# Loading, normalising and turning the first four tiles beside the modulation, and three PSUM banks each for the projection and the delta rule

### What does this kernel compute?

```python
def reference(x, c, w_ada, ...):                       # one layer; x is (8, 2048, 1024) float32
    mod = (silu(c) @ w_ada + b_ada)[:, None, :]
    sh_m, sc_m, g_m, sh_f, sc_f, g_f = split(mod, 6)   # 6 vectors of 1024
    h = rmsnorm(x, pre_mix_norm_w) * (1.0 + sc_m) + sh_m
    y = token_mixer(h, ...)
    x = x + g_m * rmsnorm(y, post_mix_norm_w)
    h = rmsnorm(x, pre_ffn_norm_w) * (1.0 + sc_f) + sh_f
    y = square(relu(h @ w_ff1)) @ w_ff2                # 1024 -> 4096 -> 1024
    return x + g_f * rmsnorm(y, post_ffn_norm_w)

def token_mixer(h, w_in, ...):
    qkv, z, a, b, s_b, s_c, s_h = split(h @ w_in)      # 3592 columns
    q, k, v = silu(causal_depthwise_conv(qkv))         # 4 heads of 128; q, k are then l2-normalised
    o = gated_delta_rule_chunked(q, k, v, g(a), sigmoid(b))   # chunk after chunk, a state per head
    y_sc = s_b * causal_depthwise_conv(s_c * s_h)
    return concat(rmsnorm(o) * silu(z), y_sc) @ w_out
```

### Which lines change?

It does five things. The first four tiles of `x` are asked for ahead of most constants. The modulation's first 2,048 columns are loaded by rows (256 rows and all 2,048 columns per piece) in place of column blocks (1,024 rows and 512 columns), and one PSUM bank holds the sums over the four pieces. Tiles 2 and 3 have row buffers of their own (`ACC`), and the second pair is turned into banks 3 and 4, so that all four tiles are normalised and turned ahead of the last modulation piece. In `order_a`, the first group's steps are laid out anew (13 ticks where there were 22), and the second group's `ln` steps begin at tick 6 of the first round where it was 2. The projection's ring has 3 banks, and the delta rule 3 where it had 4, which also changes the order of its steps.

```diff
@@ -38,7 +38,7 @@
 NSET = 3
-NPD = 4
+NPD = 3
@@ -237,10 +237,15 @@
-    ln_group(0, 0, 3)
-    tk.now += 22
...
     loads = [("load", 8 + i, 0, 0) for i in range(3)]
+    for t in range(GT):
+        for k in range(3):
+            tk.put(1, 2 * t + k, ("ln", t, 0, k))
+    for p in range(2):
+        tk.put(1, 10, ("ht", p, 0, 0))
+        tk.put(0, 12, ("ht", p, 0, 1))
+    tk.now += 13
@@ -259,7 +264,7 @@
         if r + 1 < NGR:
-            ln_group(r + 1, 2, 6 if r > 0 else 3)
+            ln_group(r + 1, 2 if r > 0 else 6, 6 if r > 0 else 3)
@@ -346,8 +351,8 @@
-T0_USE = [(_s[0], _s[1]) for _s in OA if (_s[0] == "ht" and _s[3] == 0) or (_s[0] == "dn" and _s[3] == 24) or (_s[0] == "lnb" and _s[3] == 7 and _s[1] % 2 == 0)]
-T1_USE = [(_s[0], _s[1]) for _s in OA if (_s[0] == "ht" and _s[3] == 0) or (_s[0] == "dn" and _s[3] == 2) or (_s[0] == "lnb" and _s[3] == 7 and _s[1] % 2 == 0)]
+T0_USE = [(_s[0], _s[1]) for _s in OA if (_s[0] == "ht" and _s[3] == 0 and _s[1] != 1) or (_s[0] == "dn" and _s[3] == 24) or (_s[0] == "lnb" and _s[3] == 7 and _s[1] % 2 == 0)]
+T1_USE = [(_s[0], _s[1]) for _s in OA if (_s[0] == "ht" and _s[3] == 0 and _s[1] != 1) or (_s[0] == "dn" and _s[3] == 2) or (_s[0] == "lnb" and _s[3] == 7 and _s[1] % 2 == 0)]
@@ -420,7 +425,7 @@
         ptbs = [t[:, :] for t in ptbs]
-        PD = pbanks[2:6]
+        PD = pbanks[3:6]
@@ -455,7 +460,7 @@
         bst = Arena(BS_BASE, 2048).alloc(2048, F32)
-        wst = [R3[:, i * 4096:(i + 1) * 4096].rearrange("p (k n) -> p k n", k=8) for i in range(4)]
+        wst = [R3[:, i * 4096:(i + 1) * 4096].rearrange("p (k n) -> p k n", k=2) for i in range(4)]
@@ -511,6 +516,14 @@
+        def xn_of(t):
+            return ACC[t % 2].bitcast(BF16) if t in (2, 3) else XN[t % 2]
+        def turned(p, side):
+            return pbanks[3 + side].bitcast(BF16) if p == 1 else ptbs[side]
@@ -612,7 +625,7 @@
         def ring_bank(kind, idx, part):
-            return pbanks[RING[(kind, idx, part)] % 2]
+            return pbanks[RING[(kind, idx, part)] % 3]
@@ -685,10 +698,10 @@
                 n = RING[(kind, idx, part)]
-                if n - 2 < 4:
-                    pe.wait_ge(ada_dve, ada_after[n - 2])
-                    return pbanks[n % 2]
-                was, j, at = RING_USER[n - 2]
+                if n - 3 < 4:
+                    pe.wait_ge(ada_dve, ada_after[3])
+                    return pbanks[n % 3]
+                was, j, at = RING_USER[n - 3]
@@ -701,14 +714,11 @@
                     pe.wait_ge(sm_act, SM_AT[(was, j)])
-                return pbanks[n % 2]
+                return pbanks[n % 3]
...
             def ada(j, ps):
-                stg = wst[j] if j < 4 else wst2[j % 2]
-                if j < 4:
-                    pe.wait_ge(wst_in[j], 16)
-                else:
-                    pe.wait_ge(wst2_in[j % 2], 16 * (j // 2 - 1))
+                stg = wst2[j % 2]
+                pe.wait_ge(wst2_in[j % 2], 16 * (j // 2 - 1))
@@ -744,24 +754,34 @@
+            def ada_first(kp):
+                pe.wait_ge(wst_in[kp], 16)
+                for fb in range(16):
+                    for k in range(2):
+                        i = pe.matmul(pbanks[0][:, fb:fb + 1], lhsT=wst[kp][:, k, fb * 128:(fb + 1) * 128], rhs=cactb[:, 2 * kp + k:2 * kp + k + 1],
+                                      start=(kp == 0 and fb == 0 and k == 0), stop=(kp == 3 and k == 1), skip_group_check=True)
+                i.then_inc(ring_pe, 1)
...
             pe.wait_ge(cact_dve, 13)
-            for j in range(4):
-                if j >= 2:
-                    pe.wait_ge(ada_dve, ada_after[j - 2])
-                ada(j, pbanks[j % 2])
+            for kp in range(3):
+                ada_first(kp)
...
                     pe.wait_ge(ln_act, 4 * idx + 4)
-                    t_free(T0_USE, T0_USE.index(("ht", idx)), True)
-                    t_free(T1_USE, T1_USE.index(("ht", idx)), False)
+                    if idx != 1:
+                        t_free(T0_USE, T0_USE.index(("ht", idx)), True)
+                        t_free(T1_USE, T1_USE.index(("ht", idx)), False)
...
                             at = (kc % 4) * 256 + a * 128
-                            i = pe.transpose(ptbs[kc // 4][:, at:at + 128], XN[a][:, kc * 128:(kc + 1) * 128], ident)
+                            i = pe.transpose(turned(idx, kc // 4)[:, at:at + 128], xn_of(2 * idx + a)[:, kc * 128:(kc + 1) * 128], ident)
...
                     i.then_inc(ht_pe, 1)
+                    if idx == 1:
+                        ada_first(3)
@@ -998,10 +1018,10 @@
                 if kind == "ln":
-                    sc, xn = SCOL[idx % 4], XN[idx % 2]
+                    sc, xn = SCOL[idx % 4], xn_of(idx)
...
                         x_landed(act, idx)
-                        if idx >= 2:
+                        if idx >= 4:
@@ -1015,7 +1035,7 @@
                     for kc in range(4):
-                        act.activation(out=hTs[g][:, kc, idx % 2 * 256:(idx % 2 + 1) * 256], in_=ptbs[0][:, kc * 256:(kc + 1) * 256], func=AF.Identity,
+                        act.activation(out=hTs[g][:, kc, idx % 2 * 256:(idx % 2 + 1) * 256], in_=turned(idx, 0)[:, kc * 256:(kc + 1) * 256], func=AF.Identity,
@@ -1168,7 +1188,7 @@
                 had = ada_after[j] - ADA_INC[vec]
-                dve.wait_ge(ring_pe, j + 1 if j < 4 else ring_done("ada", j, 0))
+                dve.wait_ge(ring_pe, 4 if j < 4 else ring_done("ada", j, 0))
@@ -1221,7 +1241,7 @@
             for j in range(4):
-                ada(j, pbanks[j % 2])
+                ada(j, pbanks[0][:, 4 * j:4 * j + 4])
@@ -1232,7 +1252,7 @@
                     for kc in range(4, 8):
-                        dve.tensor_scalar(out=hTs[g][:, kc, idx % 2 * 256:(idx % 2 + 1) * 256], in0=ptbs[1][:, (kc - 4) * 256:(kc - 3) * 256],
+                        dve.tensor_scalar(out=hTs[g][:, kc, idx % 2 * 256:(idx % 2 + 1) * 256], in0=turned(idx, 1)[:, (kc - 4) * 256:(kc - 3) * 256],
@@ -1397,7 +1417,7 @@
             for j in range(4):
-                pool.dma_start(out=wst[j], in_=wada_d[:, :, j * 512:(j + 1) * 512]).then_inc(wst_in[j], 16)
+                pool.dma_start(out=wst[j], in_=wada_d[:, 2 * j:2 * j + 2, 0:2048]).then_inc(wst_in[j], 16)
@@ -1412,11 +1432,7 @@
             pool.memset(Sbf, 0.0).then_inc(s_set, 1)
-            pool.wait_ge(const_in[4], 16)
-            pool.tensor_copy(out=bias8[:, 0:4], in_=dtb).then_inc(coef_pool, 1)
-            pool.wait_ge(cact_dve, 1)
-            pool.tensor_copy(out=coef8[:, 0:4], in_=negA).then_inc(coef_pool, 1)
-            pool.wait_ge(coef_pool, 7)
+            pool.wait_ge(coef_pool, 5)
@@ -1471,6 +1487,12 @@
                     if step == 0:
+                        if idx == 0:
+                            pool.wait_ge(const_in[4], 16)
+                            pool.tensor_copy(out=bias8[:, 0:4], in_=dtb).then_inc(coef_pool, 1)
+                            pool.wait_ge(cact_dve, 1)
+                            pool.tensor_copy(out=coef8[:, 0:4], in_=negA).then_inc(coef_pool, 1)
+                            pool.wait_ge(coef_pool, 7)
@@ -1580,11 +1602,11 @@
-            for i in (6, 5, 9, 10, 11, 0):
+            for i in (6, 5):
...
                 load_x(t, xe_in[t // 2])
-            for i in (7, 4, 1, 3, 8, 2):
+            for i in (0, 9, 10, 11, 7, 4, 1, 3, 8, 2):
```

### What does the profiler show before the change?

The page is one execution under the profiler, slowest core; times in us unless marked ns, Lnnn a source line. Parts: engine busy times, 40 slices in busy tenths (PEclk is TensorE's granted clock), DMA queues, the critical chain, the costliest instruction groups (busy, mean ns, idle before and its releaser), DMA issues.

```text
span 1092.1 us, 21853 instructions; the slowest of 8 cores (1081.1 to 1092.1 us)
## 1 busy us (share of the span) xinstructions
PE 890.9 (82%) x7024; PEld 555.6 (51%) x7024; DVE 568.5 (52%) x1030; ACT 476.7 (44%) x1115; POOL 210.3 (19%) x481
## 2 busy tenths in 40 slices
PE   0166687786787887779878899999999999999996
PEld 0132354443443544445544566666665666666663
DVE  1057578674785776776674333535353534333323
ACT  1266466744766554555556323233323232232311
POOL 5022333421223122242321100101000000000000
PEclk9998789997898998999979999999999999999998
DMA  9999447336001002221960870202020201001000
GB/s 172 181 184 149 59 87 126 49 79 90 28 21 39 2 2 40 40 40 14 156 104 2 145 126 1 78 1 78 2 77 2 79 1 59 20 34 45 1 40 38
DMA packets 45324, 67.90 MB, mean 62 GB/s; under 512 B 4000, under 2 KB 33824, under 8 KB 45216
## 3 DMA queue, kind: packets, MB, share of 16 engines
q0 software_dynamic: 35424, 38.82, 25.2%
q1 hardware_dynamic: 9792, 27.70, 7.6%
HBM read 96.93 MB, written 8.39 MB: 96 GB/s over the span
## 4 chain that ended last, share of the span: by engine, by line
PE 62%; issue 11%; DVE 9%; ACT 9%; DMA 5%; POOL 3%; DVEq 1%; ACTq 0%; POOLq 0%
PE pb L954 21%; PE pb L973 15%; PE pb L790 12%; PE pb L802 4%; DMA arena<-w_ada 3%; DVE arena L1250 2%; DMA arena<-w_out 2%; ACT arena L991 1%; ACT arena L988 1%; ACT arena L1035 1%; DVE arena L1355 1%; POOL arena L1426 1%; PE pb L839 1%; ACT arena L1018 1%; PE ptb L744 1%
## 5 line engine op out<-in xcount | busy, mean ns | idle before, releaser
L790 PE MATMUL pb<-arena 128*128 128x512 bf16 x896 | 247.1, 408 | 38.8 <-ACT arena L1035 24.2
L954 PE MATMUL pb<-arena 128*128 128x256 bf16 x2048 | 228.6, 273 | 1.8 <-DVE arena L1299 1.8
L973 PE MATMUL pb<-arena 128*128 128x512 bf16 x1024 | 228.4, 379 | 0.0
L954 PEld LDWEIGHTS pb<-arena 128*128 128x128 bf16 x2048 | 200.3, 98 | 31.8 <-issue 2.2
L1137 ACT ACTIVATE arena<-pb 128x512 f32<-128x512 f32 x128 | 76.4, 597 | 258.1 <-PE pb L954 240.0
L1379 DVE TENSOR_TENSOR arena<-arena 128x512 bf16<-128x512 f32 x128 | 87.6, 691 | 175.6 <-ACT arena L1137 175.6
L973 PEld LDWEIGHTS pb<-arena 128*128 128x128 bf16 x1024 | 99.6, 98 | 110.9
L790 PEld LDWEIGHTS pb<-arena 128*128 128x128 bf16 x896 | 80.7, 102 | 116.3 <-issue 64.7
L1250 DVE SCALAR_TENSOR_TENSOR arena<-arena 128x512 f32<-128x512 f32 x144 | 108.8, 764 | 33.0 <-ACT arena L1035 24.6
L1424 POOL TENSOR_SCALAR arena<-arena 128x1 f32<-128x1 f32 x64 | 14.6, 229 | 483.4 <-DVE arena L1387 193.2
L802 PE MATMUL pb<-arena 128*128 128x512 bf16 x256 | 71.6, 414 | 9.1 <-DVE arena L1295 6.3
(11 more groups left out here) (165 smaller groups left out, 1209.7 us busy)
## 6 DMA issues: line engine op xcount, KB each, us to landing
arena<-x SPq DMA_DIRECT2D x32, 512.0 KB, 4.6
arena<-w_ff POOLq DMA_DIRECT2D x16, 1024.0 KB, 18.2
arena<-w_ada POOLq DMA_DIRECT2D x12, 1024.0 KB, 16.3
out<-arena SPq DMA_DIRECT2D x16, 512.0 KB, 2.6
arena<-w_in POOLq DMA_DIRECT2D x7, 1024.0 KB, 72.7
arena<-w_out POOLq DMA_DIRECT2D x2, 1024.0 KB, 15.4
arena<-b_ada SPq DMA_DIRECT2D x4, 256.0 KB, 8.4
arena<-w_post SPq DMA_DIRECT2D x2, 256.0 KB, 13.0
```

The costliest lines, as they stand in the source:

```text
L790: i = pe.matmul(ps, lhsT=lhsT, rhs=rhs, start=(kc == 0), stop=(kc == 7))
L954: i = pe.matmul(pbanks[n % 2][:, j * 256:(j + 1) * 256], lhsT=w[:, kc, c0:c0 + 128], rhs=yT[:, kc, g * 256:(g + 1) * 256], start=(kc == 0) ...
L973: i = pe.matmul(pbanks[2 + 2 * t + nh], lhsT=hidT[b % 2][:, f, t * 128:(t + 1) * 128], rhs=ff2_s[:, fc, nh * 512:(nh + 1) * 512], start=(f ...
```

### How long did it take before?

| | before |
|---|---|
| median of 3 runs (lowest to highest) | 1093.27 us (1092.79 to 1093.44) |
| the profiled execution's own time | 1094.21 us |
| its span on the slowest core (core 4) | 1092.1 us |
| spans of the eight cores | 1081.1 to 1092.1 us |
| TensorE matmul / VectorE / ScalarE / GpSimd busy | 82% / 52% / 44% / 19% of the span |
| TensorE matmul busy from 60 to 116 us | 32.45 of 56.00 us |
| TensorE matmul busy from 300 to 400 us | 81.77 of 100.00 us |
| TensorE matmul busy from 600 to 1085 us | 465.73 of 485.00 us |

### Did it help?

Change in run time: -1.0%.

| | before | after |
|---|---|---|
| median | 1093.36 us (1092.79 to 1095.13, 4 runs) | 1082.42 us (1079.79 to 1086.27, 4 runs) |
| ratio to before, 95% interval | | 0.9900 [0.9864, 0.9936] |
| span of the slowest core in the profiled execution | 1092.1 us (core 4) | 1078.9 us (core 0) |
| TensorE matmul busy, share of the span | 890.9 us, 82% | 884.5 us, 82% |

The kernel became 1.0% faster, 10.9 us by the medians. Executions in which one die ran at a lower granted clock (1104 to 1198 us) are left out of all ratios of this document.

The account below looks back on a forecast made before the run. The prediction took a serial stretch behind the modulation weights to bound the kernel's start. From 1093.3 us it took 8 (start), 1 (load) and 5 (third bank), added 4 (lost bank), and gave 1083 us, range 1074 to 1091.

Parts of the forecast that it names:

- earlier start of the projection, with the faster load: Kernel start: first projection matmul at 51.5 us, 8 us earlier; longer runs in the w_ada load add an estimated 1 us.
- third bank of the projection: Between the start and the MLP, TensorE waits 24.2 us for ScalarE to free a projection bank; another saves about 5 us.
- fourth bank of the delta rule lost: Delta rule: longest wait, 17.9 us, is for data and other waits are short, so the loss is about 4 us.
- The serial stretch behind the modulation weights: Kernel start: second tile pair is normalised only after the last modulation matmuls at 42.65 us; first projection matmul at 59.75.
- The faster load of the modulation weights: Kernel start: longer runs in the w_ada load may bring the projection's start forward, by an estimated 1 us.
- The step that failed first: Kernel start: a w_in piece takes about 8.7 us, the first lands near 51.3; first projection matmul at 51.5, 8 us earlier.
- The second step that failed: After the projection's start: nothing seen absorbs the 8 us gain, as the pieces of w_in stay ahead of VectorE.
- The mis-sized term: Projection banks: of 24.2 us waits, half fall in the first group, paced by VectorE and ScalarE; about 5 us saved.
- the matmul behind VectorE's mask as the sign (2.2 us): Delta rule, line 889: a short wait of 2.2 us, read as showing that losing a bank costs about 4 us.
- The way to the slower side that the forecast named: Delta rule: eviction stalls over 1 us in each of 16 chunks, plus new-order waits, cost 15 us: 1096 us; slower, chance 0.08.
- The second part of that way: Delta rule: the new order of steps adds waits; together with the eviction stalls this costs 15 us, ending at 1096 us.

### Why the prediction came out right, though each of its terms was off

The main cause of the measured outcome is the third PSUM bank of the projection. Adding it alone, with the same start, the same order and three banks for the delta rule, moved the time from 1.0040 to 0.9900 of the kernel before: 15.3 us. The delta rule's lost bank took 5.9 us of that back. The whole rearrangement of the start, which the forecast took for the main gain, gave 1.5 us (ratio 0.9986 [0.9971, 1.0001] with the old banks). The forecast was 1083 us, the measured median 1082.42. That the sum agreed to 1 us is luck: each of its terms was off, and the errors cancelled. The three measured terms are the steps from one kernel to the next, so that they add up by construction.

| term | forecast | measured |
|---|---|---|
| earlier start of the projection, with the faster load | -9 us | -1.5 us |
| third bank of the projection | -5 us | -15.3 us |
| fourth bank of the delta rule lost | +4 us | +5.9 us |
| sum | -10 us | -10.9 us |

**The serial stretch behind the modulation weights was taken away as forecast.** All four tiles were ready early, and the gates came 12.5 us sooner, at 46.3 us (medians of the eight cores), ahead of the 49 us or so that the forecast allowed for. The faster load of the modulation weights, an estimate of 1 us with no row behind it, was not run alone; their last piece landed 2.8 us sooner, with the first four tiles of `x` asked for earlier at the same time.

**The step that failed first: that the first piece of `w_in` lands near 51 us, so that the projection begins 8 us earlier.** It was had by dividing a wait of 26.2 us for three pieces into three equal parts, counted from 42.6 us. That wait began later, at 44.8 us, and the pieces did not come evenly: in the kernel before, on the profiled core, the last modulation piece landed at 42.5 us and the three at 53.7, 63.0 and 71.0. The first took 11 us, while the `x` of tiles 4 to 7 landed beside it (51 to 59 us). In the changed kernel it came later still, at 56.9 us on the profiled core: TensorE waited 9.2 us for it, and over the eight cores the projection began only 2.9 us earlier than before (medians, 59.8 and 56.9 us). What kept it back was that `x`, asked for just as the piece's turn came: with `x` asked for only behind the piece, the piece landed at 50.1 us and the projection began at 50.4 us. Why it came later than before (medians, 54.2 and 56.5 us), with the modulation weights there sooner, is open; what the constants that moved behind `x` add was not tried.

**The second step that failed: that nothing afterwards absorbs an earlier start.** With the new start and the old banks, the projection began 3.4 us earlier, the second group's gates came 4.6 us earlier, the MLP 2.7 us, and the time was only 1.5 us shorter, with no change just inside its interval. With three banks each and `x` later, a projection that began 10.0 us earlier than with the old start brought 5.5 us. In these two kernels the median core of an execution ended 7.7 us earlier (1079.9 and 1072.2 us, medians of the runs), but the metric is the slowest core. In the profiled execution with `x` later, the eight cores took 133.7 to 139.7 us for the second group's stretch, with the same matmuls, at granted clocks of 0.96 to 0.90, and the three cores at 0.94 or more had the three shortest spans. So cores with a lower granted clock hold the metric back; how much of the missing gain that is, and whether the earlier start brought it about, is open.

**The mis-sized term: that a third bank saves about 5 us, since VectorE and ScalarE set the pace of the first group anyway.** The row read for it, 24.2 us for ScalarE at the projection's line, was only part of the ring's waits. The same ring is filled at the lines of the gates, the sums of squares, the modulation and the output projection, and is waited for behind VectorE too: the waits for a bank of it were 14.0 us in the first group and 43.9 us in the three later ones. In the first group, VectorE and ScalarE did not set the pace alone: adding the third bank alone shortened the stretch from the first projection matmul to the second group's gates from 54.2 to 50.1 us. Nor is such a wait worth its full length: with the third bank added alone, the waits at the ring's lines in the three later groups fell from 47.1 to 14.5 us, and nearly two thirds of that came back as waits for the delta rule's data and banks (43.7 to 64.6 us), which the in-order TensorE now reaches sooner. From the first projection matmul to the MLP the time fell from 559.8 to 542.1 us (all medians of the eight cores).

**The delta rule's lost bank was sized nearly right, by the right mechanism but from the wrong line.** The forecast took the matmul behind VectorE's mask as the sign (2.2 us), and that row is a wait for data. The new waits came mostly at the next matmul, where the bank to be filled is still being evicted by ScalarE or VectorE for another chunk: at that line, on core 0, the waits for the bank were 0.4 us with four banks and 23.6 us with three in the changed kernel. The way to the slower side that the forecast named, stalls on delta-rule evictions by over 1 us in each of the 16 chunks, did happen: with the bank taken away and two banks for the projection, all such waits grew from 1.0 to 31.1 us (medians of the eight cores), nearly 2 us a chunk. But the loss cost only 5.9 us, some 0.4 us a chunk, because TensorE then waited less for data. The second part of that way, that the new order of steps adds waits, did not hold: with that order on four banks the time was 0.9997 [0.9985, 1.0009] of before, and the waits for the bank were back at 1.0 us.

### What carries over to other kernels?

Where an in-order engine fills a ring of banks, add up the waits for a bank at every line that fills the ring, by whatever engine ended them, and leave out the waits for data at these lines, before sizing another bank; then look at which other waits the engine will reach sooner, since here nearly two thirds of the waits that the third bank saved came back as those of the delta rule. The same holds for a bank that is taken away: 30 us of new waits cost 6. A prologue that is no longer held by compute can be held by the next transfer, as here: see when that transfer lands and which loads run beside it, and ask for the one that the next matmul needs first. When parts of a change pull in different directions, run each alone: here a sum that was right to 1 us had its largest term wrong by 7.5 us and another by 10. Where the metric is the slowest of eight cores, look at the median core as well.

### What did the runs show of the hardware that was not expected?

The granted clock of the mixer's stretches moved the matmul time by several us between kernels that issue the same work. In the third group's stretch (gates to gates) on core 0, the kernel with the new start and 2 banks for the projection and 4 for the delta rule, and then that with 2 and 3, show (the columns are the stretch, its length, busy us of TensorE matmul, weight load, VectorE, ScalarE and GpSimd, granted clock, DMA share, GB/s):

```profile
249.70:381.00 131.30, 104.01 (x895) 58.62 (x892) 92.31 (x172) 82.28 (x218) 31.82 (x84) 0.91 0.12 30
```

```profile
253.50:383.30 129.80, 99.89 (x898) 57.69 (x896) 92.46 (x174) 83.68 (x219) 32.76 (x84) 0.96 0.11 28
```

The matmul time is 4.1 us less at a clock of 0.96 than at 0.91, and on this core the stretch is 1.5 us shorter in the kernel that is slower as a whole. Over the eight cores the medians are 104.5 us of matmuls at 0.90 against 100.5 at 0.95, but the stretch is 1.0 us longer in the second kernel (131.6 and 132.6 us), as TensorE waits more in it. In the second group's stretch it is the other way round: 106.7 us at 0.92 against 109.7 at 0.91. These means lie between the clock's two levels, 1.2 and 2.4 GHz: most of the stretch ran at 2.4.

The cores of one execution differ as much. With `x` later and three banks each, the second group's stretch on core 0 and on core 3:

```profile
101.30:241.00 139.70, 107.97 (x1068) 66.09 (x1069) 98.32 (x180) 82.71 (x206) 45.15 (x98) 0.90 0.58 91
104.20:237.90 133.70, 103.10 (x1070) 64.04 (x1071) 98.39 (x180) 82.66 (x206) 45.52 (x98) 0.96 0.60 96
```

What in the order of waits before it sets the share at 1.2 GHz was not tested.
